# Chunk inverse of a recurrent mixer in 64x64 quarters, a last layer in column halves, small stationary operands in column quarters

### Which function is being tuned?

```python
# layer AB (once), layer C (once), each followed by a squared-ReLU MLP; all float32, d_model 1024, d_ff 4096
z = rms_norm(x, g) @ w_in
oa = rwkv7_mix(z[..., :A_COLS])        # 8 heads x 64, 512 prompt tokens in chunks of 64, and 16 sample tokens a core
ob = s5_mix(z[..., A_COLS:])           # 32 groups x 16 channels, 64 complex states each
x = x + concat(oa, ob) @ w_out
x = x + square(relu(rms_norm(x, g) @ w1)) @ w2
x = x + attention_64_frame_chunks(rms_norm(x, g) @ w_qkv) @ w_out
x = x + square(relu(rms_norm(x, g) @ w1)) @ w2
```

### Which lines change?

The 128x128 matrices of the inverse, which are zero outside two 64x64 blocks, become two 64x64 products each, on row and column halves of the array. The masks and copies shrink from 128 to 64 columns a matrix. Both the matrix and its transpose now come out of `first_level` on PE, and one DVE operation masks both. The dense layers after the keys use 80 columns in place of 96, and each of their products is made in two column halves of the stationary operand. Products with a moving operand of 2, 18 or 36 columns are made in four column quarters, and two groups of products with an identity become transposes.

```diff
-NO = 96
+NO = CH + ST                                   # 80
...
+        FOURTHS = [slice(32 * c, 32 * c + 32) for c in range(4)]
...
             def s5_y(j5, j):
...
-                    last = mm(PS[:, 6, at:at + 2 * YC], CL(j5)[:, ri, j, 1:1 + L5].rearrange("p t c -> p (t c)"), ...
+                    for c in FOURTHS:
+                        last = mm(PS[c, 6, at:at + 2 * YC], cl[:, c], HSS[j5 % 2][:, ri, j].rearrange("p g c -> p (g c)"), ...
...
             def kk_back(p):                    # and the same in ln_back
...
-                    last = mm(PS[:, kk_back_bank(p) + t // 4, (t % 4) * P:(t % 4 + 1) * P], TK[:, t * P:(t + 1) * P], IDN,
-                              start=True, stop=True)
+                    last = tr(PS[:, kk_back_bank(p) + t // 4, (t % 4) * P:(t % 4 + 1) * P], TK[:, t * P:(t + 1) * P], IDN)
...
             def gram(p, g):
...
-                            last = mm(PS[:, BANK[g] + hh, at:at + P], x[half(hh), tok], AK[half(hh), p % 2, tok], start=True, stop=True)
+                        for c in range(2):
+                            tok = slice(t * P + c * CH, t * P + c * CH + CH)
+                            for hh in range(2):
+                                last = mm(PS[half(c if a else 1 - c), BANK[g] + hh, at:at + 64], x[half(hh), tok],
+                                          AK[half(hh), p % 2, tok], start=True, stop=True)
...
             def level_x(p, l, gs=range(3)):
...
                         for u in range(4):
-                            last = mm(PS[:, BANK[g], u * P:(u + 1) * P], GM[:, g, u, 0], TT[:, g, 1, u], start=True, stop=True)
+                            at = 256 + 64 * u
+                            for c in range(2):
+                                far = half(1 - c)
+                                last = mm(PS[half(c), BANK[g], at:at + 64], GM[far, g, u % 2, 0, u // 2], TT[far, g, 1, u],
+                                          start=True, stop=True)
...
             def level_t(p, l, gs=range(3)):
...
                             if l + 1 < LEVELS[g]:
-                                mm(PS[:, BANK[g] + 1, cols], TT[:, g, 0, u], XM[:, g, u], start=True, stop=True)
-                            last = mm(PS[:, BANK[g], cols], XM[:, g, u], TT[:, g, 0, u], start=True, stop=True)
+                                for c in range(2):
+                                    mm(PS[half(1 - c), BANK[g] + 1, cols], TT[half(c), g, 0, u], XM[half(c), g, u], start=True, stop=True)
+                            for c in range(2):
+                                last = mm(PS[half(c), BANK[g], cols], XM[half(c), g, u], TT[half(c), g, 0, u], start=True, stop=True)
...
+            def products(out, wt, x, first, last):
+
+                if x.shape[-1] == ND:
+                    return mm(out, wt, x, start=first, stop=last)
+                for c in range(2):
+                    ins = mm(out[half(c)], wt[:, half(c)], x, start=first, stop=last)
+                return ins
...
             def masked(g, dst, at, mask):
...
-                    return tt(dst, PS[:, BANK[g], :].rearrange("p (u c) -> p u c", c=P),
-                              cstt(mask).unsqueeze(1).broadcast_to((P, 4, P)), M)
+                    return tt(dst, PS[:, BANK[g], 256:512].rearrange("p (u c) -> p u c", c=64),
+                              mask64(mask).unsqueeze(1).broadcast_to((P, 4, 64)), M)
```

More of the change, by code:

```diff
@@ L84 @@
 PRM_COLS = _at
-C_ID, C_ONE, C_BD, C_BEFORE, C_UPTO, C_L1, C_U1, C_CEN, C_LV = range(9)
-C_I64 = (C_LV + 5) * P
+C_ID, C_ONE, C_BD, C_CEN = range(4)
+M_BEFORE, M_UPTO, M_U1, M_L1, M_LV = range(5)
+C_MASK = 4 * P
+C_I64 = C_MASK + (M_LV + 5) * 64
 C_M16 = C_I64 + 64
@@ L127, in hybrid_step @@
         with ExitStack() as c0:
-            GM = sb("GM", [P, 2, 4, 2, P], F32, c0)
-            TT = sb("TT", [P, 2, 2, 4, P], F32, c0)
-            XM = sb("XM", [P, 2, 4, P], F32, c0)
+            GM = sb("GM", [P, 2, 2, 2, 2, 64], F32, c0)
+            TT = sb("TT", [P, 2, 2, 4, 64], F32, c0)
+            XM = sb("XM", [P, 2, 4, 64], F32, c0)
         WB = sb("WB", [P, 4, SLOT])
@@ L244, in hybrid_step, with mask64 @@
         IDN, ONES, BD = cstt(C_ID), cstt(C_ONE), cstt(C_BD)
+        def mask64(i, n=1):
+            return CS[:, C_MASK + i * 64:C_MASK + (i + n) * 64]
         I64 = CS[:, C_I64:C_I64 + 64]
@@ L564, in s5_y @@
                 for ri in range(2):
-                    last = mm(PS[:, 6, at:at + 2 * YC], CL(j5)[:, ri, j, 1:1 + L5].rearrange("p t c -> p (t c)"),
-                              HSS[j5 % 2][:, ri, j].rearrange("p g c -> p (g c)"), start=(ri == 0), stop=(ri == 1))
+                    cl = CL(j5)[:, ri, j, 1:1 + L5].rearrange("p t c -> p (t c)")
+                    for c in FOURTHS:
+                        last = mm(PS[c, 6, at:at + 2 * YC], cl[:, c], HSS[j5 % 2][:, ri, j].rearrange("p g c -> p (g c)"),
+                                  start=(ri == 0), stop=(ri == 1))
                     for g in range(2 if ri == 0 else 0):
-                        mm(PS[:, 6, at + YC * g:at + YC * (g + 1)], TOE[:, 2 * j + g], UC[:, j5, 4 * g + j, NC5 - YC:NC5],
-                           start=False, stop=False)
+                        for c in FOURTHS:
+                            mm(PS[c, 6, at + YC * g:at + YC * (g + 1)], TOE[:, 2 * j + g, c], UC[:, j5, 4 * g + j, NC5 - YC:NC5],
+                               start=False, stop=False)
                 if j == 3:
@@ L613, in kk @@
                     at = min(t * P, T - P)
-                    last = mm(PS[:, 5, kk_at(p) + 2 * t:kk_at(p) + 2 * t + 2], TK[:, at:at + P], BD[:, 0:P:64], start=True, stop=True)
+                    for c in FOURTHS:
+                        last = mm(PS[c, 5, kk_at(p) + 2 * t:kk_at(p) + 2 * t + 2], TK[:, at:at + P][:, c], BD[:, 0:P:64],
+                                  start=True, stop=True)
                 last.then_inc(kk_sum, 1)
@@ L661, in ln_squares @@
                     at = t * (ND - P)
-                    last = mm(PS[:, 5, LN_AT + 2 * t:LN_AT + 2 * t + 2], LO(p)[:, at:at + P], BD[:, 0:P:64], start=True, stop=True)
+                    for c in FOURTHS:
+                        last = mm(PS[c, 5, LN_AT + 2 * t:LN_AT + 2 * t + 2], LO(p)[:, at:at + P][:, c], BD[:, 0:P:64],
+                                  start=True, stop=True)
                 last.then_inc(ln_sum, 1)
@@ L728, in gram @@
             def gram(p, g):
-                for hh in range(2):
+                for a, x in enumerate((BETA, KAPPA(p))):
                     for i, t in enumerate(GROUPS[g]):
-                        tok = slice(t * P, (t + 1) * P)
-                        for a, x in enumerate((BETA, KAPPA(p))):
-                            at = 256 * i + P * a
-                            last = mm(PS[:, BANK[g] + hh, at:at + P], x[half(hh), tok], AK[half(hh), p % 2, tok], start=True, stop=True)
+                        at = 128 * a + 64 * i
+                        for c in range(2):
[3 more added lines that the diff above has]
+                                          AK[half(hh), p % 2, tok], start=True, stop=True)
                 last.then_inc(gram_done, 1)
             def read_grams(p):
[L741 to L744, removed]
+                for a, x in enumerate((BETA, KAPPA(p))):
+                    for c in range(2):
+                        tok = slice(D0 + c * CH, D0 + c * CH + CH)
+                        for hh in range(2):
+                            mm(PS[half(c), 4 + hh, 64 * a:64 * a + 64], x[half(hh), tok], RR[half(hh), p % 2, c * CH:c * CH + CH],
+                               start=True, stop=True)
                 for hh in range(2):
@@ L756, in first_level @@
                     for u in range(4):
-                        last = tr(PS[:, BANK[g], u * P:(u + 1) * P], GM[:, g, u, 0], IDN)
+                        gm, cols = GM[:, g, u % 2, 0, u // 2], slice(64 * u, 64 * u + 64)
+                        for c in range(2):
+                            far = half(1 - c)
+                            mm(PS[half(c), BANK[g], cols], I64[far], gm[far], start=True, stop=True)
+                            last = mm(PS[far, BANK[g] + 1, cols], gm[far], I64[far], start=True, stop=True)
                 else:
@@ L772, in values_in @@
                     for hh in range(2):
-                        g, u = unit(t, hh)
-                        mm(PS[:, 6, P * t + 64 * hh:P * t + 64 * hh + 64], GM[:, g, u, 1], TOK[:, t, 2, half(hh)], start=True, stop=True)
+                        at = P * t + 64 * hh
+                        for c in range(2):
+                            mm(PS[half(c), 6, at:at + 64], GM[half(c), t // 2, hh, 1, t % 2], TOK[half(c), t, 2, half(hh)],
+                               start=True, stop=True)
                 pe.wait_ge(gm_ready, 3 * p + 3)
@@ L802, in level_t @@
                         for u in range(4):
-                            cols = slice(u * P, (u + 1) * P)
+                            cols = slice(64 * u, 64 * u + 64)
                             if l + 1 < LEVELS[g]:
```

(81 more changed lines are left out.)

8 lines of the change are left out of this document (3 added, 5 removed).

### What does the profiler show before the change?

How to read it: one execution, slowest core, us unless ns; L and a number is a source line. 1 busy time by engine, 2 the same in 40 slices (tenths; PEclk the granted TensorE clock), 3 DMA queues, 4 the chain that set the end, 5 groups by cost and what they waited for, 6 DMA issues and landing times.

```text
span 713.3 us, 13777 instructions; the slowest of 8 cores (701.1 to 713.3 us)
## 1 busy us (share of the span) xinstructions
PE 685.7 (96%) x6000; PEld 639.2 (90%) x6000; DVE 288.6 (40%) x821; ACT 180.6 (25%) x411; POOL 1.6 (0%) x6
## 2 busy tenths in 40 slices
PE   4998989999999999999999999999999989999998
PEld 4886878877998988888888899999999889999998
DVE  2877998546447456636533211110002731111000
ACT  5301121143345353452433221110001222111000
POOL 0000000000000000000000000000000000000000
PEclk9999978979989999999999999999999979999999
DMA  8993200012630000000100799998776627989500
GB/s 248 327 297 66 37 21 22 21 30 29 179 100 3 1 4 2 1 3 2 61 1 4 274 313 339 345 365 294 274 269 235 242 100 256 291 293 294 171 6 8
DMA packets 35227, 103.91 MB, mean 146 GB/s; under 512 B 18144, under 2 KB 21568, under 8 KB 24032
## 3 DMA queue, kind: packets, MB, share of 16 engines
q1 hardware_dynamic: 25952, 98.36, 41.7%
q10 hardware_dynamic: 9152, 4.64, 2.9%
q0 software_dynamic: 64, 0.03, 0.0%
HBM read 100.46 MB, written 2.80 MB: 145 GB/s over the span
## 4 chain that ended last, share of the span: by engine, by line
PE 82%; DVE 8%; DMA 4%; ACT 2%; ACTq 2%; issue 1%; SPq 1%; DVEq 0%
PE PS L1040 21%; PE PS L1055 17%; PE PS L514 8%; PE PS L788 6%; PE PS L806 5%; PE PS L805 5%; DMA u_rows<-UF 3%; ACTq L1240 2%; DMA XF<-in_xT 1%; DVE GM L2055 1%; PE PS L996 1%; PE PS L568 1%; PE PS L774 1%; PE PS L699 1%; PE PS L585 1%; PE PS L565 1%
## 5 line engine op out<-in xcount | busy, mean ns | idle before, releaser
L2227 DVE TENSOR_TENSOR XR<-PS,XR 128x144 f32<-128x144 f32 (+1 forms) x32 | 8.8, 282 | 137.1 <-PE PS L1055 115.4
L806 PE MATMUL PS<-TT,XM 128*128 128x128 f32 x320 | 58.1, 278 | 0.0
L2236 DVE SCALAR_TENSOR_TENSOR H<-PS,RSTD 128x144 f32<-128x144 f32 (+1 forms) x64 | 18.1, 283 | 96.0 <-PE PS L1040 96.0
L1389 ACT ACTIVATE TT<-PS 128x1024 f32<-128x1024 f32 (+1 forms) x40 | 37.5, 938 | 71.4 <-PE PS L806 71.4
L805 PE MATMUL PS<-XM,TT 128*128 128x128 f32 x256 | 52.1, 286 | 0.0
L806 PEld LDWEIGHTS PS<-TT,XM 128*128 128x128 f32 x320 | 47.2, 195 | 0.1
L1040 PE MATMUL PS<-XG,WB 128*128 128x144 f32 (+1 forms) x384 | 45.8, 281 | 0.0
L1040 PE MATMUL PS<-XG,RB 128*128 128x96 f32 (+1 forms) x384 | 45.5, 280 | 0.0
L788 PE MATMUL PS<-TT,GM 128*128 128x128 f32 x320 | 45.2, 300 | 0.2 <-DVE TT L2080 0.2
L1040 PEld LDWEIGHTS PS<-XG,WB 128*128 128x128 f32 x384 | 45.3, 191 | 0.0
L1055 PE MATMUL PS<-H,RB 128*128 128x96 f32 (+1 forms) x384 | 45.3, 280 | 0.0
(11 more groups left out here) (419 smaller groups left out, 1149.5 us busy)
## 6 DMA issues: line engine op xcount, KB each, us to landing
WB<-in_wd SPq DMA_DIRECT2D x24, 1024.0 KB, 6.2
RB<-in_wd SPq DMA_DIRECT2D x24, 1024.0 KB, 6.1
WR<-in_wd SPq DMA_DIRECT2D x12, 1024.0 KB, 5.9
XF<-in_wd SPq DMA_DIRECT2D x12, 1024.0 KB, 8.5
EX<-in_wd SPq DMA_DIRECT2D x6, 1024.0 KB, 8.1
WB<-in_w SPq DMA_DIRECT2D x4, 1024.0 KB, 20.5
XF<-in_xT SPq DMA_DIRECT2D x8, 264.0 KB, 8.6
WR<-in_w SPq DMA_DIRECT2D x2, 1024.0 KB, 13.4
```

What stands on the lines that cost most here:

```text
L806: last = mm(PS[:, BANK[g], cols], XM[:, g, u], TT[:, g, 0, u], start=True, stop=True)
L1389: last = fn(TT[:, g, 0:n].rearrange("p a u k -> p a (u k)"), PS[:, BANK[g]:BANK[g] + n, :], ACT.Copy)
L2227: tt(XR[:, j, lo:ND], PS[:, bank, 0:ND - lo], XR[:, j, lo:ND], A).then_inc(tile_evac, 1)
L2236: stt(H[:, i, 0:n_cols], PS[:, bank, 0:n_cols], 0.0, RD[:, 0:n_cols], ALU.max, M).then_inc(tile_evac, 1)
```

### What were the times without the change?

| what | value |
|---|---|
| time, median of 3 runs | 715.51 us (715.44 to 726.28) |
| profiled execution | 715.13 us, span of its slowest core 713.3 us |
| PE busy | 685.7 us, 96% of the span |
| PEld busy | 639.2 us, 90% |
| DVE busy, ACT busy | 288.6 us (40%), 180.6 us (25%) |
| mask after a `level_x` (DVE, 128x512) | 692 ns, x40 with the first ones |
| copy after a `level_t` (ACT, mostly 128x1024) | 938 ns mean, x40 |
| mean granted TensorE clock, by core | 0.962 to 0.985 |
| DMA | 103.91 MB, mean 146 GB/s; 335 GB/s in 420 to 440 us, 360 in 460 to 480 us |

### What was expected?

PE was taken to bound both changed places; 715.5 less 57 (inverse), 38 (dense layers) and 7 (quarters, transposes) gave 613 us, 615 with a little DMA waiting; 8 times in 10 between 585 and 650.

### Faster or slower?

Change in run time: -15.0%.

The changed kernel takes 608.0 us (median of 6 runs, 605.57 to 613.38) against 715.51 us in the runs before the prediction. The ratio of the two times is 0.8499, interval 0.8446 to 0.8552. All ratios and comparisons are of executions in which no die ran at a visibly lower clock than the other; where a median contains such an execution, the single ones are given. The profiled execution took 607.58 us.

The account below looks back on a forecast made before the run.

Parts of the forecast that it names:

- PE bounds both places: Inverse and dense layers after the keys: PE was said to be busy for 96% of the span and to wait little.
- A 64x64 instruction costs 15 ns on four quadrants in turn, and some 34 on two: Inverse: prices from the old trace, 15 ns on four quadrants, 34 ns alternating two column halves, against about 0.11-0.12 us before.
- 73 us of products saved, 16 us of it lost to new waits for masks and copies: Recurrent passes: 18 us less product time a pass, 73 in four; 4 us of new waits each, so 57 us remain.
- 38 us in the dense layers, less 2 us of waiting for weights: Dense layers after the keys: 1,280 instructions save 38 us; the 13 MB ring lead covers most weights; DMA waiting turns 613 into 615.
- 80 ns for a pair of column halves: Dense layers after the keys: two halves of 80 columns should take some 80 ns, against 110 for 96 columns whole.
- 7 us for quarters and transposes: Products made in column quarters and those turned into transposes were to save some 7 us together.
- Halves that do not overlap, 746 us: Rival: 80-column halves cost 67 ns apiece, 134 against 110; dense loses 31 us, inverse gains nothing; 0.01 for slower.

### Why was the prediction right, and which of its terms were off?

The forecast was 615 us, 585 to 650, and faster by over 2%; 608.0 was measured. The sum came out well partly by luck, because two terms missed in opposite directions.

The main cause of the 107 us is that TensorE has less to do in the recurrent passes: its products were cut down to the blocks that are not zero, and laid on quadrants of the array in turn, so that several ran at once. PE's busy time there fell from 237 to 154 us and the stage from 244 to 171. With the same instructions in another order, eight in a row on one quadrant, the two products of a level took 42 and 41 ns an instruction in place of 31 and 17. The stage then took 192.8 us, against 171.9 for the changed order on the same chip. So the overlap carries 21 of the 73 us (18 by the ratios of the whole kernel), and some 50 were still there without it. They are mostly the smaller products: one old product is two instructions of 110 ns, 220 ns, and its successor is four 64x64 instructions, 164 ns at 41 ns each with no overlap and 68 ns at 17. The shorter masks and copies carry little: with each of them made twice the stage took 185.5 us, 14 more.

The other large part is the halves of the dense layers, 28 us: with their old form put back into the changed kernel it took 633 us, against 605 beside it.

Point by point:

- PE bounds both places. Right for the passes. In the last MLP it holds only at the end; before that PE stops again and again for its instructions.
- A 64x64 instruction costs 15 ns on four quadrants in turn, and some 34 on two, the price of column halves in the old trace. Right: 17 and 31 ns. Reading the price of a new form from lines that have it already was the step that carried the forecast.
- 73 us of products saved, 16 us of it lost to new waits for masks and copies. The waits were not there. PE stands idle 9.5 us more in the passes (16.3 against 6.8), but only some 2 us of its idle time are waits for a mask or copy of the inverse. Its work shrank by 83 us, part of it from the quarters and transposes that the forecast booked apart. The stage gave 73 us in place of 57. With every mask and copy made twice, 36 us more of VectorE and ScalarE, it gave back 14, so there was room, though not for all of that.
- 38 us in the dense layers, less 2 us of waiting for weights, since the ring of 13 MB covers most of what is left. The work is right: over the last two stages PE's busy time fell 37 us. The waiting is the step that failed. The ring did its part, and each weight slot of the last MLP landed at least 26 us before its use on the slowest core. What was not in the forecast is the supply of instructions. PE takes them in blocks of 256, of 16 KB. Before the change a block lasted 14 us (128 matmuls of 110 ns, each with its weight load). With halves it is worth 5.1 us at 40 ns a matmul, but while the weights kept the DMA engines 99% busy at 334 GB/s, PE came to a new block only every 6.4 to 7.7 us. PE is idle 16 us in the last stage against 5 before. With half the weight bytes loaded for the last MLP the stops are gone, the idle time is 5 us again, and the kernel takes 597.1 us. So the dense term was 28 us and not 36.
- 80 ns for a pair of column halves. The same number was measured on the slowest core, but at a clock of 0.81; at 1.00 a pair takes 67.6 ns. The price was too high, and the clock, which was not in the forecast, made it fit.
- 7 us for quarters and transposes. Not tested alone. The first stage, in which most of them lie, is 9.6 us shorter, but its clock was also 0.97 in place of 0.91.
- Halves that do not overlap, 746 us: did not happen. 296 half instructions in 10 us are 67.6 ns a pair.

The clock matters less than its figure suggests. In the last MLP some cores hold 0.81 (80 ns a pair) and others 1.00 (67.6 ns), yet they end within 12 us of each other. The faster cores only wait longer for instructions: core 2 stands idle 17.1 us at this line against 10.5 us on core 7, and its stops, too, are 127 recorded matmuls apart, 6.2 to 7.4 us.

### What carries over to other kernels?

Where a product does not fill the array, or its time does not shrink with its columns, cut the stationary operand into halves or quadrants and alternate them: the order is worth as much thought as the cut. Before counting on the new speed, set the new demand against the DMA rate that the trace already shows. Here that is 64 KB of weights in 160 ns, 410 GB/s against 334, which a full ring covered, and twice the instructions, which nothing covered. Look at where a wait falls before giving it a cause: here the profile put it down to no engine, and that it came back after the same number of instructions told what it was. And padding that looks like waste may hold up the clock: without it and without the halves this kernel took 759 us.

### What did the runs show of the hardware that was not expected?

PE stopping for its own instructions in the last MLP: up to 2.8 us for 256 instructions while weights fill the DMA engines, none when the weight bytes are halved or the weights are all in.

Whole products of 80 columns held the granted clock at 0.50 for 250 us of unbroken PE work after the pauses of the attention, 212 ns an instruction, on all eight cores of the profiled execution and on 17 of 24 in the three others. The same kernel with 96 columns, pauses included, showed 0.96 over that stage on its slowest core, and with 80 columns in halves the slowest core had 0.80. Why the whole 80-column products do not bring the clock back, and why some cores escape, is left open.

A third value, 0.81, held on cores 0, 1, 6 and 7 from 575 to 590 us with 80-column halves, while cores 2 to 5 had 1.00:

```profile
575.00:590.00 15.00, 15.00 (x372) 15.00 (x369) 0.73 (x3) 0.00 (x0) 0.00 (x0) 0.81 0.05 11
...
575.00:590.00 15.00, 15.00 (x440) 15.00 (x438) 0.72 (x3) 0.00 (x0) 0.00 (x0) 1.00 0.05 12
```

(core 0, then core 2). With 96-column halves all eight cores had 1.00 in 580 to 590 us of the profiled execution and took 80.6 ns a pair (248 instructions in 10 us), so both forms end near 80 ns on the slowest core. The Trainium skill's "TensorE: Matmul & The Clock Gate", Part 1, tells of a current limiter that takes a whole die to 13/16 of the clock (0.81) under dense work. The value agrees with the 0.81 measured here; that two cores of a die had it and two had not does not.
